# Reordering the score, turn and weigh steps of the local attention pipelines in a two-layer diffusion trunk

**Profile.** How to read it: one execution, slowest core, us unless ns; L and a number is a source line. 1 busy time by engine, 2 the same in 40 slices (tenths; PEclk the granted TensorE clock), 3 DMA queues, 4 the chain that set the end, 5 groups by cost and what they waited for, 6 DMA issues and landing times. The chain is left out here.

```text
span 3668.5 us, 53340 instructions
## 1 busy us (share of the span) xinstructions
PE 3323.6 (91%) x20560; PEld 2488.8 (68%) x20560; DVE 1195.4 (33%) x2905; ACT 956.6 (26%) x2175; POOL 498.5 (14%) x661
## 2 busy tenths in 40 slices
PE   6999999989994799999999789898899299999995
PEld 4888755557552688778878565565765188888874
DVE  3212267667425110111011263556753401001103
ACT  3111156656431110111111142244543111111111
POOL 0010233110000111101111130234000000000002
PEclk8999999999996899999999899999999599999997
DMA  6326455462234677777777730101312678898896
GB/s 215 121 101 117 146 166 183 147 160 78 76 111 172 216 259 256 255 249 268 259 250 270 208 130 0 52 19 42 85 52 100 218 278 311 304 318 315 309 319 230
DMA packets 381891, 675.51 MB, mean 184 GB/s; under 512 B 80752, under 2 KB 119840, under 8 KB 375520
## 3 DMA queue, kind: packets, MB, share of 16 engines
q1 hardware_dynamic: 344608, 542.91, 43.4%
q10 hardware_dynamic: 23664, 83.90, 6.5%
q0 software_dynamic: 13472, 46.80, 5.4%
HBM read 587.38 MB, written 92.36 MB: 185 GB/s over the span
## 5 line engine op out<-in xcount | busy, mean ns | idle before, releaser
L2257 PE MATMUL experts_gu_ps<-experts_xT,experts_wg 128*128 128x160 f32 (+1 forms) x4096 | 552.3, 288 | 4.5 <-DVE experts_xT L2185 2.6
L2257 PE MATMUL experts_gu_ps<-experts_xT,experts_wu 128*128 128x160 f32 (+1 forms) x4096 | 548.9, 287 | 0.0
L2257 PEld LDWEIGHTS experts_gu_ps<-experts_xT,experts_wg 128*128 128x128 f32 x4096 | 529.4, 192 | 19.3 <-issue 19.3
L2257 PEld LDWEIGHTS experts_gu_ps<-experts_xT,experts_wu 128*128 128x128 f32 x4096 | 524.5, 191 | 0.0
L2227 PE MATMUL experts_y_ps<-experts_wd,experts_hid 128*128 128x512 f32 x1024 | 452.3, 597 | 0.0
L2198 DVE TENSOR_TENSOR experts_hid<-experts_sil,experts_gu_ps 128x160 f32<-128x160 f32 (+1 forms) x256 | 78.0, 305 | 940.9 <-ACT experts_sil L2162 940.9
L2162 ACT ACTIVATE experts_sil<-experts_gu_ps 128x160 f32<-128x160 f32 (+1 forms) x256 | 74.5, 291 | 1106.1 <-PE experts_gu_ps L2257 1106.1
L2227 PEld LDWEIGHTS experts_y_ps<-experts_wd,experts_hid 128*128 128x128 f32 x1024 | 190.6, 190 | 231.3 <-issue 228.5
L2202 DVE TENSOR_SCALAR experts_y<-experts_y_ps,experts_wt 128x512 f32<-128x512 f32 x32 | 24.0, 751 | 449.4 <-PE experts_y_ps L2227 449.4
L2574 PE MATMUL front_pb_ps<-kept_hT,front_ahead_w 128*128 128x512 f32 (+1 forms) x384 | 138.7, 521 | 0.7 <-DVE kept_dt L2631 0.7
L2129 POOL DMA_INDIRECT moe<-experts_y,experts_ixs x32 | 50.8, 1588 | 609.0 <-DVE experts_y L2202 609.0
(11 more groups left out here) (429 smaller groups left out, 4756.2 us busy)
## 6 DMA issues: line engine op xcount, KB each, us to landing
experts_wg<-in_l_w_gate SPq DMA_DIRECT2D x64, 2048.0 KB, 8.4
experts_wu<-in_l_w_up SPq DMA_DIRECT2D x64, 2048.0 KB, 13.4
experts_wd<-in_l_w_down SPq DMA_DIRECT2D x64, 2048.0 KB, 11.6
attn_a_mod_w<-in_l_w_mod ACTq DMA_DIRECT2D x36, 1024.0 KB, 4.9
proj<-proj_ob ACTq DMA_DIRECT2D x60, 256.0 KB, 2.3
proj_ahead_w<-in_l_w_in SPq DMA_DIRECT2D x6, 2048.0 KB, 9.6
mix_xr<-res SPq DMA_DIRECT2D x18, 512.0 KB, 4.0
res<-mix_xr ACTq DMA_DIRECT2D x18, 512.0 KB, 2.6
```

The lines of the kernel that those rows point to most:

```text
L2257: mm = nc.tensor.matmul(GU[f % 2][:, part, 0:N], w[:, h, k, c * P:(c + 1) * P], xT[:, k, :], start=(k == 0), stop=(k == KD - 1))
```

**Timings so far.**

| what | before |
|---|---|
| time, median of 3 runs | 3670.25 us (3670.12 to 3671.67) |
| time of the profiled execution | 3670.25 us |
| span of the profiled execution | 3668.5 us |
| TensorE matmul busy | 3323.6 us (91%) |
| VectorE busy | 1195.4 us (33%) |
| ScalarE busy | 956.6 us (26%) |
| scores of near, first to last start | 752.2 to 944.4 us |
| scores of band, first to last start | 2578.8 to 2704.5 us |
| mean granted TensorE clock | 0.95 |

**Task.**

```python
def row_block(args):                       # layer 0: a query row of 64 tokens, 8 rows x 16 columns of keys + 256 context keys
    ...
    s_nb = jnp.einsum('bwhd,bwkhd->bhwk', q_r, k_nb).astype(jnp.float32) * scale + bias.astype(jnp.float32)
    s_cx = jnp.einsum('bwhd,bmhd->bhwm', q_r, k_ctx).astype(jnp.float32) * scale
    p = jax.nn.softmax(jnp.concatenate([s_nb, s_cx], axis=-1), axis=-1).astype(v.dtype)
    return (jnp.einsum('bhwk,bwkhd->bwhd', p[..., :n_keys], v_nb)
            + jnp.einsum('bhwm,bmhd->bwhd', p[..., n_keys:], v_ctx))
...
def block(args):                           # layer 1: 128 queries, 3 blocks of 128 keys + 256 context keys + a sink
    ...
    s_loc = jnp.where(valid, s_loc, -jnp.inf)
    s_ctx = jnp.einsum('bqgrd,bmgd->bgrqm', qb, k_ctx).astype(jnp.float32) * scale
    p = jax.nn.softmax(jnp.concatenate([s_loc, s_ctx, sink], axis=-1), axis=-1).astype(v.dtype)
    return (jnp.einsum('bgrqk,bkgd->bqgrd', p[..., :span], vb)
            + jnp.einsum('bgrqm,bmgd->bqgrd', p[..., span:span + m], v_ctx))
```

**Modification.** Only the order of the steps of one item, and the places of two waits, change; each engine does the same operations.

- TensorE: the scores of item n+3 come first, ahead of rounds 0 to 2 of item n. The multiplications with the values of rounds 0 and 1 follow directly; round 3 is transposed behind them, and then come the rest, `prepare`, the last round's multiplication and the factor.
- VectorE: the first chunk of scores comes ahead of its first round's copy; its further round is copied after the second chunk of scores.
- ScalarE: the first exponential comes ahead of its copies of rounds.

```diff
--- before.py
+++ after.py
@@ -1432,14 +1432,11 @@
                     waiting = [m for m in range(2) if ahead < ITEMS]
                     if n >= 1:
                         turned_factor(n - 1)
-                    mine = [j for j in range(len(rounds(tile(n)))) if (turn_at[n] + j) % 2 == 0]
-                    for j in mine:
-                        if j < 3:
-                            turned(act, n, j)
                     if waiting:
                         exp(ahead, waiting.pop(0))
-                    if 3 in mine:
-                        turned(act, n, 3)
+                    for j in range(len(rounds(tile(n)))):
+                        if (turn_at[n] + j) % 2 == 0:
+                            turned(act, n, j)
                     for m in waiting:
                         exp(ahead, m)
                     for which, tiles in prep_of(n):
@@ -1502,19 +1499,18 @@
                     mine = [j for j in range(len(rounds(tile(n)))) if (turn_at[n] + j) % 2 == 1]
                     if n >= 1:
                         output(n - 1)
-                    for j in mine:
-                        if j < 3:
-                            turned(dve, n, j)
                     if todo:
                         scores(ahead, todo[0], 0)
                         scores(ahead, todo[0], 1)
-                    if 3 in mine:
-                        turned(dve, n, 3)
+                    if mine:
+                        turned(dve, n, mine[0])
                     if n + 1 < ITEMS:
                         reciprocals(n + 1)
                     for j in todo[1:]:
                         scores(ahead, j, 0)
                         scores(ahead, j, 1)
+                    for j in mine[1:]:
+                        turned(dve, n, j)
                     for which, tiles in prep_of(n):
                         at = turn_at[n + 1] - 1
                         if at % 2 == 1:
@@ -1570,18 +1566,14 @@
                     if n % NQ == 0 and j == 0:
                         pe.wait_ge(v_in[i % BUFS], START + 16 * (i // 2 + 1 if near else 1))
                     pe.wait_ge(t_out[at % 2], START + at // 2 + 1)
+                    if j == 0 and n >= 1:
+                        pe.wait_ge(o_out, START + n)
                     for b, (m, _, vt, first, last) in enumerate(rounds(tile(n))[j]):
-                        mm = nc.tensor.matmul(O[m * HD:(m + 1) * HD, n % 2, 0, :], v[:, i % BUFS, vt, m * HD:(m + 1) * HD], aT[:, 4 * j + b, :],
+                        nc.tensor.matmul(O[m * HD:(m + 1) * HD, n % 2, 0, :], v[:, i % BUFS, vt, m * HD:(m + 1) * HD], aT[:, 4 * j + b, :],
                                          start=first, stop=last)
                     if j == len(rounds(tile(n))) - 1:
-                        mm.then_inc(o_done, 1)
-
-                def turn_factor(n):
-
-                    pe.wait_ge(rw_done, START + n + 1)
-                    if n >= 1:
-                        pe.wait_ge(o_out, START + n)
-                    nc.tensor.transpose(O[:, n % 2, 1, :], rw[:, n % 4].rearrange("p m c -> p (m c)"), K.ident[:])
+                        pe.wait_ge(rw_done, START + n + 1)
+                        nc.tensor.transpose(O[:, n % 2, 1, :], rw[:, n % 4].rearrange("p m c -> p (m c)"), K.ident[:]).then_inc(o_done, 1)
 
                 for at, (which, tiles) in enumerate(FIRST):
                     prepare(0, which, tiles, at)
@@ -1592,17 +1584,17 @@
                     ahead = n + AHEAD
                     todo = list(range(len(chunks(tile(ahead))))) if ahead < ITEMS else []
                     turns = len(rounds(tile(n)))
+                    for j in todo:
+                        score(ahead, j)
                     for j in range(min(turns, 3)):
                         turn_round(n, j)
-                    for j in todo:
-                        score(ahead, j)
-                    for j in range(3, turns):
-                        turn_round(n, j)
-                    turn_factor(n)
+                    for j in range(turns - 1):
+                        weigh_values(n, j)
+                        if j == 1 and turns > 3:
+                            turn_round(n, 3)
                     for which, tiles in prep_of(n):
                         prepare(n // NQ + 1, which, tiles, turn_at[n + 1] - 1)
-                    for j in range(turns):
-                        weigh_values(n, j)
+                    weigh_values(n, turns - 1)
 
 
 def mix_out(nc, name, K, first, tiles, mixed, mod, g_post, g_pre, res, normed, affinity):
```

**Predicted.** The prediction took TensorE to set the pace in both local attentions, with the change making it and VectorE wait for each other. Losses of 9 us in near and 16 us in band summed to +25 us: 3694 us, range 3679 to 3708.

**Outcome.** Slower: a run takes 1.4% more time than it did.

| | before | after |
|---|---|---|
| time, median | 3670.96 us (3670.12 to 3673.44) | 3724.02 us (3718.92 to 3726.32) |
| span of the profiled execution | 3668.5 us | 3718.9 us |
| output steps of near, first to last | 191.96 us | 216.64 us |
| output steps of band, first to last | 123.72 us | 143.27 us |

The kernel became slower by 1.4%: the ratio is 1.0138, with a 95% interval of 1.0127 to 1.0150. Of the 50.4 us between the two profiled spans, 24.7 lie in near and 19.6 in band, 44.2 together. The first output step of near comes 2.5 us later. Between near and the first output step of band another 2.7 us are lost, and 1.0 us behind band.

What follows compares the result with a forecast made beforehand.

Steps and rivals of the forecast that it cites:

- the late copy: Near and band: VectorE's last copied round moves behind both chunks of scores, and the item's last multiplications wait for it.
- the direction: Whole kernel: slower by over 0.2%, given a chance of 0.88.
- the ring: Near and band: TensorE and VectorE wait for each other; VectorE's work, about 0.9 us, plus last multiplications and factor.
- the move that was blamed: VectorE's last copied round put behind both chunks of scores in near and band; sum of losses +25 us.
- the tail of the ring: End of a full item on TensorE: last multiplications and the factor, estimated at 0.4 to 0.8 us.
- the items that were said to lose little: Near: context items and those with `prepare` lose little, leaving about 22 items at 0.4 us each, 9 us.
- a ring of 5.6 to 6.1 us against 5.3: Full near item with full scores: ring of 5.6 to 6.1 us after the change, against an estimated 5.3 before.
- The band sum of 16 us: Band: sixteen items where VectorE copies two rounds go from 4.0 to about 5.0 us, losing 1.0 each; others stay.
- The range: Whole kernel: 3679 to 3708 us around the predicted 3694 us.

**Why the prediction was wrong.**

The main cause of the loss is TensorE's new list, and in it above all the place of the scores. Before, the scores of a later item stood between the rounds (the transposed blocks of weights, which VectorE and ScalarE copy) and the multiplications of the copies with the values, and filled the time of the copying. TensorE's new order alone, with VectorE and ScalarE untouched, took 3718.2 us, 45 of the 53 us; with only the scores put back behind the rounds in that kernel it took 3682.1 us, 8 us over the kernel before. Moving the scores first and nothing else cost 31 us. So with the other engines as before the scores' place is worth 31 to 37 us, and the new places of round 3, of the factor (the transposed reciprocal sums) and of the preparing of the next pair 8 to 14 us.

| kernel | time (medians) over before, us | near and band in one trace each, over before, us |
|---|---|---|
| the change | 53 | 44.2 |
| TensorE's new order alone | 45 | 41.9 |
| the same, scores back behind the rounds | 8 | 10.1 |
| the kernel before, scores first | 31 | 25.6 |
| VectorE's and ScalarE's new order alone | 93 | 90.2 |
| the change, both of VectorE's copies ahead of the second chunk of scores | 36 | 34.1 |
| the change, factor ahead of the multiplications | 35 | 29.8 |

One limit belongs to this. The scores' place was tried only with VectorE in its old order, where it copies first. In the changed kernel VectorE reads scores first; no run put the scores back there, and the 93 us with TensorE's whole old list say that it would hardly help. What single moves gave back inside the changed kernel is 14.5 us in the two stages (the factor) and 10.2 us (the late copy); the two were not tried together, and how the rest of the 44.2 us divides stays open. VectorE's and ScalarE's new orders were always moved together. Adding the new order of VectorE and ScalarE to that of TensorE cost 2.3 us more in the stages: near became 1.8 us shorter, band 4.1 us longer.

**Right: the direction and the ring.** The prediction said that TensorE and VectorE would come to wait for each other, and the changed kernel shows it in a near item:

```profile
954.58 1.78 PE L1550 MATMUL attn_near_s_ps<-attn_near_kT,attn_near_qT 64*128 64x512 f32 x12
...
955.76 0.69 DVE L1468 CUSTOM_DVE_ANT_0 attn_near_e<-attn_near_s_ps,attn_near_bias 128x512 f32<-128x512 f32 x1 [0.47 <-PE attn_near_s_ps L1550]
...
957.42 0.69 DVE L1392 TENSOR_SCALAR attn_near_aT<-attn_near_tr_ps 128x512 f32<-128x512 f32 x1 [0.36 <-PE attn_near_tr_ps L1561]
957.75 0.85 PEld L1572 LDWEIGHTS attn_near_o_ps<-attn_near_aT,attn_near_v 128*64 128x64 f32 x16 [0.17 <-ACT attn_near_aT L1389]
...
959.44 0.42 DVE L1392 TENSOR_SCALAR attn_near_aT<-attn_near_tr_ps 128x256 f32<-128x256 f32 x1
959.91 0.20 PEld L1572 LDWEIGHTS attn_near_o_ps<-attn_near_aT,attn_near_v 128*64 128x64 f32 x4 [0.35 <-DVE attn_near_aT L1392]
960.28 0.14 PEld L1576 LDWEIGHTS attn_near_o_ps<-ident,attn_near_rw 128*128 128x128 f32 x1 [0.17 <-issue]
...
960.54 1.78 PE L1550 MATMUL attn_near_s_ps<-attn_near_kT,attn_near_qT 64*128 64x512 f32 x12
```

Scores at 954.58, read by VectorE from 955.76 (1.18 us later, as in the kernel before), the last copy ends at 959.86, the last multiplication starts at 959.91, the factor at 960.28, the next scores at 960.54: a period of 5.96 us, inside the 5.6 to 6.1 us forecast for a full near item. For a band item in which VectorE copies two rounds 5.0 us was forecast and 5.11 measured. One part of the near figure is luck: VectorE works 4.0 us in such an item and not 4.3, but it also waits 0.36 us for its first round, which the prediction did not have. The ring stands; what was wrong is which other items lose, and by what.

**Wrong step 1: the move that was blamed.** The prediction put the whole loss, 25 us, down to VectorE's last copied round standing behind both chunks of scores. With both copies put ahead of the second chunk the changed kernel took 3709.3 us, 14.8 us less (10.2 us in the two stages), and with the whole old order of VectorE and ScalarE it still took 3718.2 us. TensorE's own list was priced only as the tail of the ring; that the multiplications now follow their rounds with nothing between, and that the factor now stands between the last multiplication and the next scores in every item, was not seen. So band items in which VectorE copies a single round, early, went from 4.03 to 4.34 us, where the prediction said they stay. With the factor ahead of the multiplications they take 4.08 us: 0.26 of these 0.31 us is the factor's place.

**Wrong step 2: the items that were said to lose little.** This is what the size of the miss comes from. For near 9 us were forecast and 24.7 measured. The fifteen full near items that also prepare the next pair were counted as nearly free, for which the prediction gave no reason. They lost 15.1 us, the six band items of that kind another 3.4 us, and the band items with a single copy that do not prepare 3.8 us: 22.3 us put at nothing. Only the context items lost nothing (1.1 us less in all). The transposes of the preparing stand ahead of the last multiplication, and so inside the ring. Nine of the fifteen, those in which VectorE copies rounds 0 and 2, lost 1.28 us each, and 0.59 us of that came back with both copies ahead of the second chunk; the other six lost 0.60 us, as full items without preparing do. The timeline of one of the nine in the changed kernel:

```profile
891.30 0.66 PE L1572 MATMUL attn_near_o_ps<-attn_near_aT,attn_near_v 128*64 128x128 f32 x8 [0.52 <-DVE attn_near_aT L1392]
891.89 0.66 PE L1536 MATMUL attn_near_tr_ps<-ident,attn_near_q 128*128 128x128 f32 x4
892.47 0.44 PE L1572 MATMUL attn_near_o_ps<-attn_near_aT,attn_near_v 128*64 128x128 f32 x4
892.84 0.33 PE L1576 MATMUL attn_near_o_ps<-ident,attn_near_rw 128*128 128x128 f32 x1
893.10 1.78 PE L1550 MATMUL attn_near_s_ps<-near_ahead_kT,near_ahead_qT 64*128 64x512 f32 x12
```

TensorE waits first (0.52 us), and does the preparing (891.89 to 892.47) only afterwards, so the next scores start at 893.10, 1.8 us behind the end of the wait. That the preparing costs more by standing there is read from this timeline; no run moved it alone.

**Wrong step 3: sizes and counts.** The full near items without preparing are 17 and not 22, and lost 0.63 us each, 10.6 us in all, where 0.4 us was taken; a ring of 5.6 to 6.1 us against 5.3 would by itself have given 0.3 to 0.8. 0.26 of the 0.63 us is again the factor at the end of the list: with the factor ahead of the multiplications such an item took 5.70 instead of 5.96 us, and the whole kernel 3707.9 us, 16 us less. The band sum of 16 us was near the 19.6 measured by luck, through two errors: the items with two copies are 13 and not 16 (12 of the distances, +1.03 us each, 12.4 us), and the other 19 did lose, 7.2 us.

**The range.** Its upper end, 3708 us, lies 38 us over the kernel before. That is room for errors in the ring's length, but not for whole kinds of items left out.

A reading of the profile may stand behind this: TensorE busy for 50.00 of 50 us was taken as TensorE full. In the kernel with TensorE's new order and the scores back behind the rounds the same row says 50.00 of 50 as well, although it holds 479 matmul records where the kernel before has 516, and its near stage is 12.4 us longer; the weight loads show it, with 34.61 us against 37.81. The Trainium skill, page "Perfetto Trace Analysis", section "Identifying the Most-Contended Engine", says that TensorE's matmul busy share does not tell well how near it is to its limit, and that the arithmetic done against the peak and the busy share of the weight loads should be read instead. For the weight loads the trace agrees.

The Trainium skill, page "Trainium Architecture — The Big Picture", section "Inside one NeuronCore", says that each engine has its own instruction stream and that they meet only through semaphores. The pairs of lists show here what that means: VectorE's and ScalarE's new order with TensorE's old one took 3765.7 us (+93), TensorE's new order with the old one of the others 3718.2 us (+45), both new 3724.0 us (+53). The two single costs add up to 138 us and the change costs 53, so here the price of one engine's order depends on that of the others.

**What to carry to other kernels.**

In a loop over items on engines that execute in order, keep independent work (here the scores of a later item) between a product and its use, as long as the hand-over between them: a copy of a round took 0.69 us and began 0.7 us after the round's start. The other engine has to copy before it turns to that work: with VectorE reading the scores first, the same place of the scores cost 93 us. Price a new order by walking one item of every kind through all lists, those with extra work included. In the ring seen here, what stood between the last hand-over and the next item's first step was paid in full, 0.26 us of it in every item. Judge how full TensorE is by its weight loads in the same stretch.

**What the runs showed of the hardware that was not expected.**

TensorE's weight loads sit idle for 0.12 to 0.17 us, with no releaser named, where the shape of the weights changes. The shapes are 128x64 for the multiplications with the values, 64x128 for the scores and 128x128 for all transposes. Over the traces the usual idle time is 0.17 us from the values to anything else, 0.165 us from a round or a preparing to the values or the scores, and at least 0.12 us behind scores and behind the factor where it follows scores or values. From one transpose to another, as from the factor to the next rounds, there is none (2652.10 to 2652.16 in the timeline of the kernel with TensorE's new order and the scores behind the rounds). A band item of the kernel before, weight loads alone:

```profile
2642.04 1.17 PEld L1554 LDWEIGHTS attn_band_s_ps<-attn_band_kT,attn_band_qT 64*128 64x128 f32 x12 [0.17 <-issue]
...
2643.33 0.14 PEld L1584 LDWEIGHTS attn_band_o_ps<-ident,attn_band_rw 128*128 128x128 f32 x1
...
2643.59 1.07 PEld L1574 LDWEIGHTS attn_band_o_ps<-attn_band_aT,attn_band_v 128*64 128x64 f32 x20
...
2644.83 1.07 PEld L1565 LDWEIGHTS attn_band_tr_ps<-ident,attn_band_e 128*128 128x128 f32 x10 [0.17 <-issue]
```

The factor has a gap of 0.12 us on each side here (2643.21 to 2643.33, 2643.47 to 2643.59). With the factor last and the scores in the middle there is one change of shape fewer in a band item, which took 3.88 us instead of 4.03. What in the engine makes the gap was not tried.
